# Triangular inverses of a gated delta rule on the 32x32 diagonal blocks of all 16 matrices at once

**Profiler page.** The page is one execution under the profiler, slowest core; times in us unless marked ns, Lnnn a source line. Parts: engine busy times, 40 slices in busy tenths (PEclk is TensorE's granted clock), DMA queues, the critical chain, the costliest instruction groups (busy, mean ns, idle before and its releaser), DMA issues.

```text
span 445.0 us, 6628 instructions
## 1 busy us (share of the span) xinstructions
PE 423.6 (95%) x2398; PEld 341.2 (77%) x2398; DVE 262.4 (59%) x561; ACT 192.9 (43%) x381; POOL 199.8 (45%) x130
## 2 busy tenths in 40 slices
PE   7799999959889999999999999999999999999997
PEld 6498766858777777667666778888788899897885
DVE  2646345996993645659767556694797278224202
ACT  5653357336152453342336621777644352424100
POOL 3547222734924535555554654266716051244420
PEclk9999999969989999999999999999999699899999
DMA  8644221131323231111111112030101000004502
GB/s 265 220 126 143 79 66 47 47 96 47 95 57 90 91 96 48 49 47 47 49 47 49 48 49 69 27 94 1 47 2 49 1 0 1 1 30 145 205 0 94
DMA packets 17198, 30.78 MB, mean 69 GB/s; under 512 B 3416, under 2 KB 3728, under 8 KB 17168
## 3 DMA queue, kind: packets, MB, share of 16 engines
q1 hardware_dynamic: 17168, 30.38, 21.6%
HBM read 28.28 MB, written 2.10 MB: 68 GB/s over the span
## 4 chain that ended last, share of the span: by engine, by line
PE 79%; DVE 10%; ACT 4%; issue 2%; POOL 2%; DMA 1%; SPq 0%; DVEq 0%; ACTq 0%; POOLq 0%
PE bank L610 45%; PE bank L574 7%; PE bank L685 5%; PE bank L701 5%; PE bank L787 3%; PE bank L768 3%; DVE arena L1178 3%; PE bank L809 2%; PE bank L672 2%; PE bank L748 2%; POOL rstd L1362 2%; ACT arena L870 2%; DMA arena<-in_x 1%; DVE arena L1163 1%; DVE arena L1152 1%
## 5 line engine op out<-in xcount | busy, mean ns | idle before, releaser
L1356 POOL TENSOR_TENSOR w_lo<-w_raw,w_hi 128x1024 fp32r<-128x1024 f32 (+1 forms) x45 | 109.3, 2433 | 75.3 <-ACT w_hi L865 74.7
L870 ACT ACTIVATE arena<-bank 128x512 f32<-128x512 f32 (+5 forms) x112 | 58.2, 535 | 97.8 <-PE bank L574 30.3
L610 PE MATMUL bank<-w_hi,in_hi 128*128 128x512 f32 x192 | 76.4, 398 | 0.5 <-ACT arena L870 0.3
L610 PE MATMUL bank<-w_hi,in_lo 128*128 128x512 f32 x192 | 75.1, 391 | 0.0
L610 PE MATMUL bank<-w_lo,in_hi 128*128 128x512 f32 x192 | 75.0, 391 | 0.0
L610 PE MATMUL bank<-in_hi,w_hi 128*128 128x512 f32 (+2 forms) x168 | 65.6, 390 | 1.5 <-DVE in_lo L1094 1.0
L610 PE MATMUL bank<-in_hi,w_lo 128*128 128x512 f32 (+2 forms) x168 | 63.9, 380 | 0.0
L610 PE MATMUL bank<-in_lo,w_hi 128*128 128x512 f32 (+2 forms) x168 | 63.8, 380 | 0.1
L1424 POOL TENSOR_SCALAR arena<-arena,small 128x128 f32<-128x128 f32 (+3 forms) x32 | 36.5, 1148 | 60.4 <-DVE small L1214 60.4
L865 ACT ACTIVATE w_hi<-w_raw 128x1024 fp32r<-128x1024 f32 (+1 forms) x45 | 46.9, 1047 | 25.4 <-PE bank L610 25.1
L574 PE MATMUL bank<-consts,arena 128*128 128x128 f32 x244 | 38.9, 297 | 7.3 <-DVE arena L1178 7.1
(11 more groups left out here) (154 smaller groups left out, 606.8 us busy)
## 6 DMA issues: line engine op xcount, KB each, us to landing
w_raw<-in_w_in SPq DMA_DIRECT2D x36, 512.0 KB, 3.6
arena<-in_x SPq DMA_DIRECT2D x8, 512.0 KB, 5.4
w_raw<-in_w_out SPq DMA_DIRECT2D x8, 512.0 KB, 3.6
out<-arena SPq DMA_DIRECT2D x8, 256.0 KB, 2.1
gate<-constants SPq DMA_DIRECT2D x1, 448.0 KB, 7.4
w_raw<-in_w_in SPq DMA_DIRECT2D x1, 288.0 KB, 6.6
consts<-constants SPq DMA_DIRECT2D x1, 128.0 KB, 4.0
dnw<-in_dn_norm_w SPq DMA_DIRECT2D x1, 64.0 KB, 5.9
```

Source lines behind the costliest of these rows:

```text
L610: ins = nc.tensor.matmul(dst, a, b, start=(k == 0 and m == 0), stop=(k == KT - 1 and m == 2))
L870: nc.scalar.activation(dst, at_bank(key)[:, :] if src is None else src, func, **kw).then_inc(free(key), 1)
L1356: nc.gpsimd.tensor_tensor(w_lo[:, u % SPLIT_RING, 0:n], w_raw[:, u % RAW_RING, 0:n], w_hi[:, u % SPLIT_RING, 0:n].bitcast(F32), ALU.subtra ...
```

**Starting point.**

| | before |
|---|---|
| median of 3 runs | 446.64 us (444.06 to 448.46) |
| profiled execution, span | 445.0 us |
| TensorE busy | 423.6 us (95%) |
| VectorE busy | 262.4 us (59%) |
| ScalarE busy | 192.9 us (43%) |
| GpSimd busy | 199.8 us (45%) |
| share of TensorE in the chain that ended last | 79% |

**Task.**

```python
k_beta = kc * bc[..., None]
a_strict = where(strict, einsum(k_beta, kc) * decay, 0.0)
m = a_strict + eye
rhs = concatenate([v * beta, k_beta * exp(g_cum)], axis=-1)
u, w = solve_triangular(m, rhs)          # unit diagonal, lower
intra = where(lower, einsum(qc, kc) * decay, 0.0)
def step(state, xs):                     # over chunks
    v_new = u_i - w_i @ state
    o_i = (q_i * exp(g_i)) @ state + intra_i @ v_new
    state = state * exp(g_last) + (k_i * exp(g_last - g_i)).T @ v_new
o_d = rms_norm(o_d, dn_norm_w) * silu(dz)
h = h + concatenate([o_a, o_d]) @ w_out
```

**Change tried.** Level 0 becomes a masked copy into packed 32x32 identities and a transpose on VectorE (`pack`), for eight matrices at a time. Levels 1 to 4 work on the four 32x32 diagonal blocks of all 16 matrices, packed in 128x512: 64 matmuls of 32x32x32 for Z and 64 for U at each level, one masked copy, one copy-out and one transpose for all matrices. Levels 5 and 6 keep their sizes but run for all 16 matrices at once. The inverses start when the preparation of all four chunks is done. The dz projection is cut into 16 quarters of 6 matmuls, which stand between the steps of the levels and no longer in the preparation; the recurrence of all chunks comes behind the levels. GpSimd writes the identities and clears the inverses.

```diff
-    plan.extend([("conv", "dv", 0), ("conv", "dv", 1)])
-    unit("dz", 0)
-    plan.extend([("dA", 0), ("dec", 0), ("dec", 1), ("conv", "dv", 2)])
-    unit("dz", 1)
-    plan.extend([("dS", 0), ("dB", 0), ("conv", "dv", 3), ("decT", 0), ("dec", 2), ("dec", 3), ("dA", 1), ("dS", 1),
-                 ("silu", "dv")])
-    unit("dz", 2)
-    plan.extend([("dE", 0), ("dC", 0), ("dB", 1), ("decT", 1), ("decT", 2), ("dA", 2), ("dA", 3), ("dS", 2),
-                 ("dS", 3)])
-    unit("dz", 3)
-    plan.extend([("dE", 1), ("dC", 1), ("dB", 2), ("allbanks",), ("dV", 0), ("vB", 0), ("dV", 1), ("vB", 1),
-                 ("dV", 2), ("dV", 3), ("ones", 0)])
-
-    mix = {0: ("decT", 3), 1: ("dC", 2), 2: ("dE", 2), 3: ("dB", 3), 5: ("dC", 3), 6: ("dE", 3)}
-    for l in range(LEVELS):
-        plan.extend([("Z", c, l) for c in (0, 1)])
-        if l + 1 < MASKED:
-            plan.append(("ones", l + 1))
-        if l in mix:
-            plan.append(mix[l])
-        plan.extend([("TU", c, l) for c in (0, 1)])
-        if l == 0:
-            plan.extend([("vB", 2), ("vB", 3)])
-    plan.extend([("uw", 0, "u"), ("uw", 1, "u"), ("uw", 1, "w")])
+    plan.extend([("blank",), ("allbanks",), ("dA", 0), ("dec", 0), ("dec", 1), ("conv", "dv", 0), ("dA", 1),
+                 ("dS", 0), ("dB", 0), ("decT", 0), ("dec", 2), ("dec", 3), ("dS", 1), ("dA", 2), ("dB", 1),
+                 ("dC", 0), ("dE", 0), ("decT", 1), ("conv", "dv", 1), ("dS", 2), ("dA", 3), ("units",), ("dB", 2),
+                 ("dC", 1), ("dE", 1), ("decT", 2), ("pack", 0), ("conv", "dv", 2), ("dS", 3), ("dB", 3), ("dC", 2),
+                 ("dE", 2), ("decT", 3), ("dC", 3), ("dE", 3), ("pack", 1), ("fourbanks",)])
+    pieces = [(n, q) for n in range(4) for q in range(4)]
+
+    def piece(count=1):
+
+        for _ in range(count):
+            n, q = pieces.pop(0)
+            plan.append(("quarter", UNITS.index(("dz", (2 * n, 2 * n + 1))), q))
+            if (n, q) == (3, 3):
+                plan.append(("evac", "dz"))
+
+    piece(2)
+    plan.append(("conv", "dv", 3))
+    for l in range(1, LEVELS):
+        plan.append(("Z", l))
+        if l == 1:
+            plan.append(("silu", "dv"))
+        if 2 <= l <= 5:
+            plan.extend([("dV", l - 2), ("vB", l - 2)])
+        piece()
+        plan.append(("U", l))
+        piece()
+    piece(len(pieces))
+    plan.extend([("uw", 0, "u"), ("uw", 1, "w"), ("uw", 1, "u"), ("kv", 0), ("uw", 2, "w"), ("o", 0), ("ws", 1),
+                 ("onorm", 0), ("uw", 2, "u")])
     plan.extend([("dzw", t) for t in range(NT)] + [("mixC", k) for k in range(KT // 2)])
-    mix = {0: ("kv", 0), 1: ("o", 0), 2: ("oscale", 0), 3: ("ws", 1), 4: ("kv", 1), 5: ("o", 1)}
-    for l in range(LEVELS):
-        plan.extend([("Z", c, l) for c in (2, 3)])
-        if l in mix:
-            plan.append(mix[l])
-        plan.extend([("TU", c, l) for c in (2, 3)])
-        if l in (1, 5):
-            plan.append(("onorm", l // 4))
-    plan.extend([("uw", 2, "w"), ("uw", 2, "u"), ("uw", 3, "w"),
-                 ("oscale", 1), ("ws", 2), ("uw", 3, "u"), ("kv", 2), ("o", 2), ("ws", 3),
-                 ("onorm", 2)])
+    plan.extend([("kv", 1), ("oscale", 0), ("uw", 3, "w"), ("o", 1), ("ws", 2), ("onorm", 1), ("uw", 3, "u"),
+                 ("kv", 2), ("oscale", 1), ("o", 2), ("ws", 3), ("onorm", 2)])
...
+        zc = arena1[:, 0:2048].rearrange("p (l m n) -> p l m n", l=4, n=B32)
+        t64 = arena1[0:64, 2048:3072].rearrange("p (m n) -> p m n", n=64)
+        z64 = arena1[0:64, 3072:4096].rearrange("p (m n) -> p m n", n=64)
+        upk = arena1[:, 6144:6656].rearrange("p (m n) -> p m n", n=B32)
+        tpk = arena1[:, 6656:7168].rearrange("p (m n) -> p m n", n=B32)
...
+            def main(u, quarter=None):
...
+                    if quarter is not None and i != quarter // 2:
+                        continue
...
                 elif kind == "Z":
 
-                    c, l = a
-                    if l == 0:
-                        pe.wait_ge(kk_done, 2 * c + 2)
-                        transposes(s, [a_neg[:, c, h, :] for h in range(DH)])
+                    l = a[0]
+                    if l == 1:
+                        pe.wait_ge(packed, 2)
+                    elif l < LEVELS - 1:
+                        wait_out(pe, ("U", l - 1, 0))
                     else:
+                        pe.wait_ge(inv_set, 2)
+                        wait_out(pe, ("U", l - 1, 0))
+                    for b in range(1 if l < LEVELS - 1 else 2):
+                        wait_bank(pe, (*s, b))
+                        dst = at_bank((*s, b))
+                        for m in range(8 * b, 8 * b + 8) if l == LEVELS - 1 else range(NT * DH):
+                            if l < MASKED:
+                                for d in diagonal:
+                                    ins = nc.tensor.matmul(dst[d, m * B32:(m + 1) * B32], a_all[d, m, d], upk[d, m, :],
+                                                           start=True, stop=True)
+                            elif l == MASKED:
+                                for up, low in blocks(l):
+                                    ins = nc.tensor.matmul(dst[up, m * B32:(m + 1) * B32], a_all[low, m, up],
+                                                           upk[low, m, :], start=True, stop=True)
+                            else:
+                                up, low = blocks(l)[0]
+                                ins = nc.tensor.matmul(dst[up, m % 8 * 64:(m % 8 + 1) * 64], a_all[low, m, up],
+                                                       inv_u[low, m, low], start=True, stop=True)
+                        ins.then_inc(full((*s, b)), 1)
+                elif kind == "U":
+                    l = a[0]
+                    if l <= MASKED:
+                        wait_out(pe, ("Z", l, 0))
                         if l > 1:
-                            wait_out(pe, ("U", c, l - 1))
-                        wait_bank(pe, s)
-                        for h in range(DH):
-                            if l >= MASKED:
+                            pe.wait_ge(t_ready, l - 1)
+                    else:
+                        wait_out(pe, ("T", MASKED))
+                        pe.wait_ge(t64_set, 3)
+                    if l == MASKED:
+                        wait_bank(pe, ("T", l))
+                        up, low = blocks(l)[0]
+                        for m in range(NT * DH):
+                            ins = nc.tensor.matmul(at_bank(("T", l))[low, m * B32:(m + 1) * B32], z32[up, m, :],
+                                                   tpk[up, m, :], start=True, stop=True)
+                        ins.then_inc(full(("T", l)), 1)
+                    for b in range(1 if l < LEVELS - 1 else 2):
+                        if l == LEVELS - 1:
+                            wait_out(pe, ("Z", l, b))
+                        wait_bank(pe, (*s, b))
+                        dst = at_bank((*s, b))
+                        for m in range(8 * b, 8 * b + 8) if l == LEVELS - 1 else range(NT * DH):
+                            if l < MASKED:
+                                for d in diagonal:
+                                    ins = nc.tensor.matmul(dst[d, m * B32:(m + 1) * B32], tpk[d, m, :],
+                                                           zc[d, l - 1, m, :], start=True, stop=True)
+                            elif l == MASKED:
                                 for up, low in blocks(l):
-                                    ins = nc.tensor.matmul(at_bank(s)[up, h << l:(h + 1) << l], a_neg[low, c, h, up],
-                                                           inv_u[low, c % 2, h, low], start=True, stop=True)
-                                continue
-                            u_h = heads(zc[:, c % 2, 0, :])[:, h, :] if l == 1 else inv_u[:, c % 2, h, :]
-                            ins = nc.tensor.matmul(at_bank(s)[:, h * P:(h + 1) * P], a_neg[:, c, h, :], u_h,
-                                                   start=True, stop=True)
-                        ins.then_inc(full(s), 1)
-                elif kind == "TU":
-                    c, l = a
-                    z = heads(zc[:, c % 2, l, :])
-                    wait_out(pe, ("Z", c, l))
-                    if l:
-                        wait_t(pe, c, l - 1)
-                        for x_ in ("T", "U"):
-                            key = (x_, c, l)
-                            if key not in use:
-                                continue
-                            wait_bank(pe, key)
-                            for h in range(DH):
-                                lhs, rhs = z[:, h, :], inv_t[:, c % 2, h, :]
-                                if x_ == "U":
-                                    lhs, rhs = rhs, lhs
-                                if l < MASKED:
-                                    ins = nc.tensor.matmul(at_bank(key)[:, h * P:(h + 1) * P], lhs, rhs, start=True,
```

(169 more changed lines are left out.)

68 lines of the change are left out of this document (5 added, 63 removed).

**Forecast.** TensorE was taken to bound the stretch of 119.8 us; preparation 42, levels 44 and recurrence 22 make 108 us, about 12 us gained, less 2 for the clock: 436.5 us, 8 in 10 between 425 and 447 us.

**After the run.** The kernel now needs 4.1% more time.

| | before | after |
|---|---|---|
| median | 445.62 us (4 runs) | 464.67 us (463.02 to 465.36, 4 runs) |
| ratio to before | | 1.0407 (95%: 1.0363 to 1.0451) |
| profiled execution, span | 445.0 us | 461.2 us |
| TensorE busy | 423.6 us (95%) | 410.1 us (89%) |
| VectorE / ScalarE / GpSimd busy | 262.4 / 192.9 / 199.8 us | 245.4 / 184.4 / 204.4 us |

What follows compares the result with a forecast made beforehand.

Steps and rivals of the forecast that it cites:

- The removed and added work: Inverse levels 1 to 4: large matmuls costing about 33 us go, small ones costing 16 us come; TensorE's work falls some 19 us.
- The stretch taken as its base: Start of the dz projection to start of the output projection, 280.8 to 400.6 us, taken as 119.8 us.
- The sum of 108 us: Forecast for the whole stretch after the change: 42 + 44 + 22 us, instead of 119.8 us.
- 12 us of gain: Gain claimed on the stretch, 108 us instead of 119.8, before 2 us were taken off for the clock.
- The preparation at 42 us: Chunk preparation without dz: 42 us, bound by VectorE and round trips, about 28 us of TensorE work, 14 us new idle.
- The levels at 44 us: Inverse stage: 16 us small matmuls, 22 us quarters, about 6 us levels 5, 6 and evictions; copies hide behind 1.36 us quarters.
- The recurrence at 22 us: Recurrence of the chunks, behind the inverse levels: claimed to take 22 us.
- The clock: 2 us taken off the gain, since the granted clock fell to 0.71 in the window with small matmuls of levels 5 and 6.
- The way to a slower kernel: Small matmuls hold half clock some 25 us (12 us lost), preparation takes 50 us (8 lost): 455 us; slower by over 1%: 0.13.

**Why the prediction was wrong: the filler was needed in two places.**

**The main cause.** "All 16 matrices at once" makes three stages (preparation, levels of the inverses, recurrence) one behind the other, each full of round trips between the engines, with one filler for all three. TensorE's idle time in them rose from 4.4 to 34.9 us, and 21 us of it lie in the preparation, from which the filler had gone.

The filler is the delta-gate projection, 22 us of TensorE work that kept TensorE fed through the preparation of the chunks. Moved to the levels, it left those 21 us of waits behind, for which nothing else was at hand. Shown from one side: in the kernel before, its large inverses untouched, the projection was moved behind the preparation of three of the four chunks, and the kernel became slower by 4.8% (3.8 to 5.8%), about 21 us, more than the whole change lost (4.1%, 3.6 to 4.5%). Some 5 us of the 19 us of waits in its trace stood behind the projection, so not all of the 21 us is the missing filler. Shown from the other: in the changed kernel with the projection put back, the preparation took 51.6 us with it, where it had taken 52.4 us without. There it cost nothing; in the levels it cost 7.8 us (51.9 us with it, 44.1 us without).

Putting it back gave only 6 to 7 us, a third of the loss (458.0 us, still 2.6% slower than the kernel before), because the batched levels are one serial chain: bare of filler they still took 44.1 us, at a granted clock of 0.50. From the start of the projection to the last wait ahead of the output projection TensorE waited for 25 of 123.6 us. The lower clock is the smaller part of that: with added matmuls that held it at 1.00 the levels took 41.0 us, and 42.7 us in the same kernel without them (which had eight banks there, not four). The kernel before needed no such choice: the levels of chunks 0 and 1 ran beside the last of the preparation of chunks 2 and 3, those of chunks 2 and 3 beside the first recurrence steps, and the projection was free for the rest. That this lost overlap makes the rest of the loss is argued from the traces and not shown: no kernel was run with the small matmuls in two groups of eight matrices, one beside the preparation and one beside the recurrence.

The sum in numbers, from the end of the dv projection to the first output unit: 112.5 us before (280.8 to 393.3), 130.9 us after (278.6 to 409.5). TensorE's busy time in it fell by 12.1 us, its idle time rose from 4.4 to 34.9 us. The 18.4 us less the 2.2 us by which this execution came earlier to the stretch are the 16.2 us between the two profiled spans. The prediction missed by 28.2 us (436.5 against 464.7), which by these traces is 7.3 us from its base, 10.4 us in the preparation, 7.9 us in the levels and 4.6 us in the recurrence, less the 2 us that it had taken off for the clock.

Point by point:

- *The removed and added work.* Right. The prediction put the 1024 small matmul instructions at 16 us, or 8 if four blocks ran side by side; they took 11.9 us and 3.3 us of waits on issue between them, against 33 us for the large ones. This was the purpose of the change and it worked. TensorE's busy time fell by only 12.1 us all the same, not by the 19 us of the prediction, as matmuls of the preparation and the recurrence ran at the lower clock (one set of eight 128x256 matmuls took 3.44 us in the preparation of the kernel after and 1.89 us in that of the kernel before).
- *The stretch taken as its base.* Wrong by 7.3 us. The prediction took 400.6 us for the start of the output projection, but that was its second unit; the first began at 393.3 us, as the kernel before's timeline shows:

```profile
393.33 0.48 PE L610 MATMUL bank<-w_hi,in_hi 128*128 128x512 f32 x1
```

  The sum of 108 us was set against 119.8 us instead of 112.5, so of the 12 us of gain 7 were never there: even by its own terms it should have read 4.5 us, less 2 for the clock.
- *The preparation at 42 us, bound by VectorE and its round trips, with 14 us of new idle time.* The step that failed most: it took 52.4 us, with 21 us of idle time, and VectorE was busy for 30 of 53 us. The round trips were named but not priced. The estimate came from busy time in a stretch where TensorE had the projection to do while the other engines answered one another; such a stretch does not show how long the round trips are. They are long: three waits of 5.0, 5.0 and 7.2 us for the scaling of keys and one of 3.8 us for silu. With two convolutions taken out of VectorE's queue, two of them fell by 5.1 us together, the preparation took 45.5 us and the kernel 460.6 us, so the queue is about a quarter of these waits; the rest, put down to the round trips, was not tried by itself.
- *The levels at 44 us, with quarters of a projection unit (six matmuls of 128x512) that hide the copies.* They took 51.9 us (331.0 to 382.9). The quarters did hide the masked copies and copy-outs, but each held 1.56 to 1.6 us and not 1.36, the stage began with 2.2 us of waiting for `pack` (the level 0 copies and transpose) and at half clock (one quarter took 2.75 us), and the issue waits add 3.7 us.
- *The recurrence at 22 us.* It took 26.6 us. The projection ends late now, and GpSimd's 10 us of work on its result, which stood behind the first norm in GpSimd's order (391.4 to 401.2 us), stood in front of the output scaling: TensorE waited 5.8 us and came back at half clock. With half of that work moved behind, the wait was 1.9 us and the kernel took 461.6 us.
- *The clock.* Named, but in the wrong place. The prediction took 2 us off for the small matmuls. In the changed kernel the clock was 1.00 once the levels ran with their filler, and 0.81 in the preparation, where TensorE idled. The way to a slower kernel had the longer preparation right, at 50 us; its other half, a lower clock from four levels of small matmuls, did not come in this kernel; it came, at 0.50, when the filler was taken out of the levels. That way ended at 455 us, and slower by over 1% was given 0.13.

The Trainium skill, TensorE: Matmul & The Clock Gate, section Part 3: Packing small matmuls, says that matmuls on different 32x32 tiles of the array run side by side. By that rule, four diagonal blocks should cost less each than two; the trace agrees: 128 instructions on four blocks spanned 1.29 us, where sixteen on two blocks spanned 0.44 us. Less the 0.19 us that one of them lasts, that is 9 ns against 16 ns each.

What stays open: whether the batched inverses can win at all with another order. The best kernel run (the projection back, GpSimd's work early, added matmuls to hold the clock) took 452.8 us, 1.7% above the kernel before, and its levels alone still took 41 us.

**What to carry to other kernels.**

Work that an engine does "at no cost" beside a stage of round trips is not free to move: before moving a filler, find what the stage's waits will be without it, by following the round trip of one item through all engines, and not from busy times measured while the filler was there. Batching a serial chain over all items saved TensorE work here but took away the overlap between items; price the stages one behind the other, each with its own filler. And take the borders of a stretch from the first instruction of its next stage, looked up, since a border off by one unit here was worth more than half the forecast gain.

**What the runs showed of the hardware.**

- Short matmuls come with waits on "issue" at a regular spacing. TensorE has one in nearly every step of levels 2 to 5, once every 127 matmul instructions or so, which with their weight loads is 254 instructions: 0.2 to 0.8 us each in the changed kernel, 0.8 to 1.1 us each with the identity matmuls added. The Trainium skill, Runtime: NRT & Kernel Launch, section Instruction fetch mechanics, says that instructions are fetched in blocks of 256 and that crossing a block is mostly hidden. The spacing agrees with that. If the fetch is the cause of these waits, it is not hidden here, where a 32x32 matmul instruction came every 9 ns or so; that it is the cause was not tried.
- A stage in which TensorE was busy for 33 of 44 us, mostly with 32x32 matmuls, ran from end to end at a granted clock of 0.50, the level of 1.2 GHz, and did not rise by itself; with identity matmuls added in its waits it ran at 1.00 (2.4 GHz), in the same order of work. The same small matmuls with quarters of a 128x512 projection between them also had 1.00.
- A masked copy of 32x256 on VectorE took 0.45 us in most cases in the changed kernel, but one ran 2.5 us (333.15 to 335.64 us in the chain of waits) while GpSimd subtracted 128x1024 elements for 2.45 us from 332.88 us on:

```profile
332.88 2.45 POOL L1384 TENSOR_TENSOR w_lo<-w_raw,w_hi 128x1024 fp32r<-128x1024 f32 x1 [3.66 <-ACT w_hi L881]
```
```profile
333.15 2.49 DVE arena L1298
335.67 0.46 DVE arena L1302
```

  With GpSimd's multiplications of 128x512 moved ahead of level 1, 1.42 us each, three masked copies beside them took 1.38 us each; the same three took 0.45 us each while GpSimd was idle.
